# Six of the eight token tiles of an output product taken in three pairs, by seven products of half-size blocks of the weight

**Profile.** One profiled execution on the slowest core, in us unless ns is written; L12 is line 12 of the kernel. 1 busy time (PEld: TensorE's weight loads), 2 busy tenths in 40 slices (PEclk: granted clock), 3 DMA queues, 4 the chain that ended last, 5 costly groups with the idle time before them and its releaser, 6 DMA issues.

```text
span 1366.9 us, 18767 instructions
## 1 busy us (share of the span) xinstructions
PE 1351.1 (99%) x6462; PEld 1126.6 (82%) x6462; DVE 788.5 (58%) x1258; ACT 644.4 (47%) x1326; POOL 567.4 (42%) x399
## 2 busy tenths in 40 slices
PE   8999999999999999999999999999999999999998
PEld 6788888888888888888888888888888888888786
DVE  4773438346543835877656575755644442997632
ACT  7544544543444455345445445544544553533421
POOL 4243435345443534654434445344333544454000
PEclk9999999999999999999999999999999999999999
DMA  6132232324232323454442535345343354966421
GB/s 194 51 85 57 74 78 80 95 48 130 72 85 72 85 78 65 145 174 145 114 145 68 187 110 131 98 129 174 95 143 96 93 190 166 333 210 201 178 98 57
DMA packets 210462, 165.02 MB, mean 121 GB/s; under 512 B 32400, under 2 KB 186544, under 8 KB 210368
## 3 DMA queue, kind: packets, MB, share of 16 engines
q1 hardware_dynamic: 210224, 163.75, 40.5%
q10 hardware_dynamic: 144, 0.07, 0.0%
HBM read 117.41 MB, written 40.08 MB: 115 GB/s over the span
## 4 chain that ended last, share of the span: by engine, by line
PE 92%; DVE 3%; ACT 2%; issue 2%; SPq 1%; DMA 0%; DVEq 0%; POOLq 0%; POOL 0%; ACTq 0%
PE proj L1242 69%; PE side L1187 3%; PE proj L1187 2%; PE side L1287 2%; PE side L1266 2%; PE side L1343 2%; PE side L1352 2%; PE proj L1168 2%; PE side L1168 2%; PE side L1275 1%; PE side L1315 1%; PE side L1348 1%; PE side L1298 1%; PE side L1360 1%; PE side L1319 1%
## 5 line engine op out<-in xcount | busy, mean ns | idle before, releaser
L1080 POOL TENSOR_TENSOR w_lo<-raw,w_hi 128x512 fp32r<-128x512 f32 x161 | 236.1, 1468 | 413.5 <-ACT w_hi L1454 413.4
L1242 PE MATMUL proj<-hi_T,w_hi 128*128 128x512 f32 x832 | 338.2, 406 | 2.6 <-ACT snap L1472 1.6
L1242 PE MATMUL proj<-hi_T,w_lo 128*128 128x512 f32 x832 | 325.2, 391 | 0.0
L1242 PE MATMUL proj<-lo_T,w_hi 128*128 128x512 f32 x832 | 324.1, 390 | 0.0
L1242 PE MATMUL proj<-hi_B,w_hi 128*128 128x512 f32 x624 | 254.0, 407 | 4.8 <-ACT b_sb L1516 2.6
L1242 PE MATMUL proj<-hi_B,w_lo 128*128 128x512 f32 x624 | 244.3, 391 | 0.0
L1242 PE MATMUL proj<-lo_B,w_hi 128*128 128x512 f32 x624 | 243.8, 391 | 0.0
L1080 POOL TENSOR_TENSOR w_lo<-s_sb,w_hi 128x512 fp32r<-128x512 f32 x104 | 155.9, 1502 | 150.7 <-ACT w_hi L1454 150.6
L1242 PEld LDWEIGHTS proj<-hi_T,w_hi 128*128 128x128 f32 x832 | 156.4, 188 | 36.6 <-issue 4.0
L1242 PEld LDWEIGHTS proj<-hi_T,w_lo 128*128 128x128 f32 x832 | 156.1, 188 | 34.2
L1242 PEld LDWEIGHTS proj<-lo_T,w_hi 128*128 128x128 f32 x832 | 156.6, 188 | 30.3
(11 more groups left out here) (251 smaller groups left out, 2008.5 us busy)
## 6 DMA issues: line engine op xcount, KB each, us to landing
raw<-w_in SPq DMA_DIRECT2D x95, 512.0 KB, 6.0
m_spill<-stage SPq DMA_DIRECT2D x16, 1024.0 KB, 6.1
chunk<-m_spill SPq DMA_DIRECT2D x32, 512.0 KB, 3.8
gate_spill<-stage SPq DMA_DIRECT2D x8, 1024.0 KB, 4.3
gst<-gate_spill SPq DMA_DIRECT2D x32, 256.0 KB, 3.2
share<-share_spill SPq DMA_DIRECT2D x12, 512.0 KB, 4.8
x_sb<-x_in SPq DMA_DIRECT2D x8, 512.0 KB, 7.9
hm_spill<-stage SPq DMA_DIRECT2D x4, 1024.0 KB, 8.9
```

The costliest lines, as they stand in the source:

```text
L1080: TT(w_lo_ring[k % RING][:], src, w_hi_ring[k % RING][:].bitcast(F32), ALU.subtract).then_inc(lo_pool, 1)
L1242: mm = pe.matmul(acc(p, which), w[:, kt, :], m[:, kt, :], start=(first and kt == 0 and w is wh and m is h_hi[b]), stop=(kt == 3 and w is w ...
```

**Timings so far.**

- time, median of 3 runs: 1370.34 us (1368.57 to 1371.71)
- time of the profiled execution: 1368.68 us
- span of the profiled execution: 1366.9 us
- PE busy: 1351.1 us (99%)
- DVE, ACT, POOL busy: 788.5, 644.4, 567.4 us (58%, 47%, 42%)
- PE busy, 1260 to 1280 us and 1280 to 1300 us: 19.22 and 19.54 us of 20
- PE busy, 1300 to 1340 us: 40.00 us of 40
- DVE busy, 1260 to 1280, 1280 to 1300, 1300 to 1320 us: 16.59, 12.03, 5.66 us of 20
- POOL busy, same stretches: 0.82, 1.12, 1.10 us of 20
- DMA share and rate, 1260 to 1280 us: 0.87, 318 GB/s
- DMA share and rate, 1280 to 1300 us: 0.18, 60 GB/s

**Reference program.**

```python
merged = jax.nn.sigmoid(g_m) * branch_m + jax.nn.sigmoid(g_a) * branch_a
y = merged @ w_out.astype(x.dtype)
return x + rmsnorm(y, post_w)
...
y = xf * lax.rsqrt(jnp.mean(xf * xf, axis=-1, keepdims=True) + NORM_EPS) * w.astype(jnp.float32)
```

**Modification.** Token tiles 0 and 1 stay as they are (`YD = 2`). Tiles 2 to 7 become three more pairs, of kind `y`, that go through the seven products. Their stationary operands are the blocks of `merged` and their sums S1 to S4, through the same ring; their moving operands are `out_hi` and `out_lo` (B11, B21, B22) and four new blocks T1 to T4, differences of 512x512 blocks of `w_out`. For these, the blocks of `w_out` are loaded again, VectorE subtracts, ScalarE writes the high parts, and the low parts are written by GpSimd (T1) and VectorE (T2, T3, T4); T4 and T3 are split behind the first product of the first pair. The results of a pair are put together in `y_sb` and squared, multiplied by the weight (and by one half, which the split of `merged` carried before) and added to `x` there. `x` is loaded over the parts of `merged` that are no longer used. Semaphores are shared to make room for the new ones.

```diff
+
+    NY = NM + (NT - YD) // 2
+    pairs += [Pair("y", i, Tile("y", 0, YD + 2 * i), Tile("y", 0, YD + 2 * i + 1)) for i in range(NY - NM)]
+    seq += plan_products(NM, NY - NM)
...
+    for b, at in (("T1", no[last, "P7"] + 1), ("T2", NK), ("T4", NK), ("T3", NK + 1)):
+        sp_late[at].append(("block_in", b))
...
+        t_at = {"T1": (A_H + BLOCKS.index("T3") * BLK, A_H + (len(BLOCKS) + BLOCKS.index("T3")) * BLK),
+                "T3": (A_H + BLOCKS.index("T4") * BLK, A_H + (len(BLOCKS) + BLOCKS.index("T4")) * BLK),
+                "T2": (A_H + BLOCKS.index("B22") * BLK, A_H + (len(BLOCKS) + BLOCKS.index("B22")) * BLK),
+                "T4": (A_S + 8192, A_S + 16384)}
+        t_less = {b: at(f"t_less_{b}", [P, 4, HALF], F32, t_at[b][0]) for b in ("T1", "T3")}
+        t_sum = {b: at(f"t_sum_{b}", [P, 4, HALF], F32, v[1]) for b, v in t_at.items()}
+        t_hi = {b: at(f"t_hi_{b}", [P, 4, HALF], F32R, v[0]) for b, v in t_at.items()}
+        t_lo = {b: at(f"t_lo_{b}", [P, 4, HALF], F32R, v[1]) for b, v in t_at.items()}
+
+        y_sb = [at(f"y_sb{i}", [P, DM], F32, A_S + i % 2 * 4096 if i < YD else A_W + (i - YD) % 4 * 4096) for i in range(NT)]
...
@@ -642,12 +663,32 @@
             i = SUMS.index(name)
             eng.wait_ge(s12_done if i < 2 else s34_done, 2 * p + i % 2 + 1)
 
+        def blocks_of(p):
+
+            if pairs[p].kind == "y":
+                first, second = (merged[:, :, q.part * P:(q.part + 1) * P] for q in pairs[p].tiles)
+            else:
+                first, second = raw[p % 2][:, 0, :, :], raw[p % 2][:, 1, :, :]
+            return first[:, 0:4, :], first[:, 4:8, :], second[:, 0:4, :], second[:, 4:8, :]
+
+        def moving(p, b, kt):
+
+            if pairs[p].kind != "y":
+                return h_hi[b][:, kt, :], h_lo[b][:, kt, :]
+            if b in t_hi:
+                return t_hi[b][:, kt, :], t_lo[b][:, kt, :]
+            row, columns = (kt if b == "B11" else 4 + kt), half_of(b == "B22")
+            return out_hi[row // 2][:, row % 2, columns], out_lo[row // 2][:, row % 2, columns]
+
+        def block_wait(eng, b):
+
+            eng.wait_ge(block_low if b == "T1" else block_lo, {"T1": 1, "T2": 1, "T4": 2, "T3": 3}[b])
+
...
@@ -862,6 +917,19 @@
                     sp.wait_ge(pe_prod, no[NM - 1, ("P1", "P2", "P6", "P5")[i]] + 1)
                     sp.dma_start(out_raw[i][:], w_out[2 * i * P:(2 * i + 2) * P, :].rearrange("(k p) c -> p k c", p=P)
                                  ).then_inc(out_in[i], 16)
+                elif what == "block_in":
+                    b = it[1]
+                    w = {(k, c): w_out[k * HALF:(k + 1) * HALF, half_of(c)].rearrange("(k p) s -> p k s", p=P)
+                         for k in range(2) for c in range(2)}
+                    if b == "T4":
+                        sp.wait_ge(mg_done, 16)
+                    else:
+                        sp.wait_ge(pe_prod, no[NM - 1, {"T1": "P7", "T3": "P4", "T2": "P3"}[b]] + 1)
+                    first, less = {"T1": (w[0, 1], w[0, 0]), "T3": (w[0, 1], w[1, 1]), "T2": (w[1, 1], None),
+                                   "T4": (w[1, 0], None)}[b]
+                    sp.dma_start(t_sum[b][:], first).then_inc(block_in[b], 16)
+                    if less is not None:
+                        sp.dma_start(t_less[b][:], less).then_inc(block_in[b], 16)
                 elif what == "post_in":
                     sp.wait_ge(pe_prod, no[KT - 1, WHOLE] + 1)
                     sp.dma_start(pw_sb[:], post_w.partition_broadcast(P)).then_inc(pw_in, 16)
...
-                        g.wait_ge(m_ms, h + 1)
-                        TT(mrs[:], msq[:, h % 2], halfneg[:], ALU.pow).then_inc(m_rs, 1)
-            for t in range(NT):
-                g.wait_ge(y_ms, t + 1)
-                TT(yrs[:, t:t + 1], ysum[:, t:t + 1], halfneg[:, 0:1], ALU.pow).then_inc(y_rs, 1)
+                        g.wait_ge(mean_sq, MS_M + h + 1)
+                        TT(mrs[:], msq[:, h % 2], halfneg[:], ALU.pow).then_inc(root, 1)
+            def y_root(i):
+                t = i if i < YD else i + 1 - 2 * ((i - YD) % 2)
+                g.wait_ge(mean_sq, MS_Y + i + 1)
+                TT(yrs[:, t:t + 1], ysum[:, t:t + 1], halfneg[:, 0:1], ALU.pow).then_inc(root, 1)
+
+            def block_low_part(b):
+                g.wait_ge(block_hi, ("T1", "T2", "T4", "T3").index(b) + 1)
+                if b == "T1":
+
+                    g.wait_ge(block_sum, 2)
+                TT(t_lo[b][:], t_sum[b][:], t_hi[b][:].bitcast(F32), ALU.subtract).then_inc(block_low, 1)
+
+            def y_parts(p):
+
+                add(p, "S1")
+                add(p, "S2")
+
+
+            g.wait_ge(mg_lo, 4)
+            y_parts(NM)
+            for k in range(NK, NK + LEAD + 1):
+                if not low_dve[k]:
+                    low(k)
+            y_root(0)
+            block_low_part("T1")
+            y_root(1)
+            for i in range(2, YD):
+                y_root(i)
+            for k in range(NK, len(seq)):
+                if NK + LEAD < k + LEAD < len(seq) and not low_dve[k + LEAD]:
+                    low(k + LEAD)
+                p, name = seq[k]
+                if name == "P5" and p < NY - 1:
+                    y_parts(p + 1)
+                if name in ("P4", "P3") and p < NY - 1:
+                    y_root(YD + 2 * (p - NM) + (name == "P3"))
+            for i in range(NT - 2, NT):
+                y_root(i)
 
 
         @block.tensor
...
@@ -1214,6 +1315,8 @@
                     whole_tile(p, wh, wl)
                     return
                 b, which = PRODUCTS[name][1:]
+                if p >= NM and b in t_hi:
+                    block_wait(pe, b)
                 if p == NP and name in ("P1", "P2"):
                     pe.wait_ge(pa_done, 5 if name == "P1" else 6)
                 if name == "P1" and p >= 2:
@@ -1238,10 +1341,10 @@
                         pe.wait_ge(h_ready[b], kt + 1)
                     elif p == NP and kt % 2 == 0:
                         pe.wait_ge(hm_lo, hm_lo_no[b, kt // 2])
-                    for w, m in ((wh, h_hi[b]), (wh, h_lo[b]), (wl, h_hi[b])):
-                        mm = pe.matmul(acc(p, which), w[:, kt, :], m[:, kt, :],
-                                       start=(first and kt == 0 and w is wh and m is h_hi[b]),
-                                       stop=(kt == 3 and w is wl), skip_group_check=True)
+                    mh, ml_ = moving(p, b, kt)
+                    for i, (w, m) in enumerate(((wh, mh), (wh, ml_), (wl, mh))):
+                        mm = pe.matmul(acc(p, which), w[:, kt, :], m, start=(first and kt == 0 and i == 0),
+                                       stop=(kt == 3 and i == 2), skip_group_check=True)
                 mm.then_inc(pe_prod, 1)
 
             def gate_tokens(half):
@@ -1424,8 +1527,10 @@
                     product(k)
                 for kt in HT2_ORDER if k == 1 else ():
                     second_half(kt)
-            for t in range(NT):
+            for t in range(YD):
                 output_tile(t)
+            for k in range(NK, len(seq)):
+                product(k)
 
 
         @block.scalar
...
+                A(merged_hi[t % 2][:, rows_, :], merged[:, rows_, t * P:(t + 1) * P], ACT.Copy, scale=0.5).then_inc(mg_hi, 1)
 
             def y_squares(t, half):
                 act.wait_ge(pe_y, 2 * t + half + 1)
                 if t or half:
-                    act.wait_ge(ysq_done, 2 * t + half)
+                    act.wait_ge(row_sq, SQ_Y + 2 * t + half)
                 A(y_junk[:], y_slot(t)[:, half_of(half)], ACT.Square, scale=DM ** -0.5,
-                  accum_out=ysq[:, t, half:half + 1]).then_inc(ysq_done, 1)
+                  accum_out=ysq[:, t, half:half + 1]).then_inc(row_sq, 1)
+
+            def pair_squares(p, name):
+
+                j, half, done = {"P2": (0, 0, c11_done), "P7": (1, 1, c22_done), "P4": (1, 0, c21_done),
+                                 "P3": (0, 1, c12_done)}[name]
+                t = pairs[p].tiles[j].part
+                act.wait_ge(done, p + 1)
+                squares[0] += 1
+                act.wait_ge(row_sq, SQ_Y + squares[0] - 1)
+                A(y_junk[:], y_sb[t][:, half_of(half)], ACT.Square, scale=0.5 * DM ** -0.5,
+                  accum_out=ysq[:, t, half:half + 1]).then_inc(row_sq, 1)
+
+            squares = [2 * YD]
+
+            def block_high(b):
+                act.wait_ge(block_sum, ("T1", "T2", "T4", "T3").index(b) + 1)
+                A(t_hi[b][:], t_sum[b][:], ACT.Copy).then_inc(block_hi, 1)
 
             def square(t):
                 act.wait_ge(x_in[t], 16)
                 if t:
-                    act.wait_ge(x_sq, t)
-                A(tmp[0][:], x_sb[:, t, :], ACT.Square, scale=DM ** -0.5, accum_out=ssq[:, t:t + 1]).then_inc(x_sq, 1)
+                    act.wait_ge(row_sq, t)
+                A(tmp[0][:], x_sb[:, t, :], ACT.Square, scale=DM ** -0.5, accum_out=ssq[:, t:t + 1]).then_inc(row_sq, 1)
 
             def first_high(kt):
```

(216 more changed lines are left out.)

65 lines of the change are left out of this document (26 added, 39 removed).

**After the run.** Change in run time: +0.73%.

The changed kernel took 1380.52 us (median of 6 runs, 1375.74 to 1382.66) against 1370.38 us of the kernel before in the same comparison: a ratio of 1.0073, with a 95% interval of 1.006 to 1.0086, so 10.1 us slower. Its profiled execution took 1380.47 us with a span of 1378.7 us.

A forecast was written before the change was run, and what follows sets the result against it. The prediction took TensorE to bound the kernel, with no idle time from 1300 to 1340 us. Its terms, -8.2 + 8 + 0.8 + 1.4, gave about 2 us slower; it forecast no change, 1371 us, range 1364 to 1375.

The forecast's parts named there:

- 0.8 us for a snap: In the last new pair, between P7 and P4, the snap has no neighbour to hide it: 0.8 us added.
- The saving of 8.16 us on TensorE: Pairs behind token tile 1: 84 matmuls instead of 96, 19.04 us instead of 21.76 each, so three pairs save 8.16 us.
- The waits of 7 to 9 us at the seam: First new pair: TensorE waits about 2 to 3.5 us ahead of P6 (T2) and about 5 ahead of P7 (T3).
- some 2.3 us each: VectorE's chain from about 1294 us: differences and low parts of 2048 columns, priced from 1.22 us for 1024 columns.
- the rows that the forecast used: Profile rows of operation durations by shape, from which it priced GpSimd's S1, S2 and low parts at 1.3 to 1.5 us each.
- The tail, 1.4 us longer: At the kernel's end, an addition of 0.69 and a residual pass of 1.29 us, less overlap: about 1.4 us more.
- The likeliest case at no change: Whole kernel: 1371 us, chosen although the sum gave about 2 us slower; chance of within 0.2%: 0.45.
- their worst order: The seam's waits were said to be priced in the least favourable order, the reason for forecasting no change instead of 2 us slower.
- The strongest way to the other side: At the seam, VectorE not held by the first root and blocks split in time: 2 us of waits, 1366 us.

**Why the prediction was wrong.**

The forecast was no change, 1371 us, with 1364 to 1375 us as its range; the kernel took 1380.52 us, 10.1 us more than before. **The main cause is the splitting of the four blocks T1 to T4 at the seam, behind token tile 1, where TensorE had only two products to do meanwhile. It cost 14.6 us on TensorE's path (a wait of 6.5 us ahead of P6, which needs T2, one of 3.8 us ahead of P7, which needs T3, and 4.4 us of half clock behind them), and with that splitting left out, but the blocks loaded, the kernel took 1365.80 us, 14.7 us less than the changed kernel and 5.5 us less than the one before.**

The forecast added up 8.2 us saved against 8 us of waits, 0.8 us for a snap and 1.4 us of tail, 2 us slower in all. The traces have 7.9 us saved against 10.3, 0.8 and 2.3 us and 4.4 us of half clock, 9.9 us slower. Two steps of it failed: each operation of VectorE and GpSimd was priced at what it takes when the other engine does not meet it, and a wait of TensorE was priced at its own length.

- *The saving of 8.16 us on TensorE* held. From the first matmul behind tile 1 to the start of the last one, the kernel before took 65.05 us for six tiles; with the splitting left out the three pairs took 57.96 us, 7.1 us less, with the wait of 0.8 us between P7 and P4 of the last pair, forecast too, already in it.
- *The waits of 7 to 9 us at the seam* were forecast at the right place and for half of the right reason. They were 10.3 us. VectorE was held until 1293.95 us, as forecast, though the load of `x` came 0.9 us after the root of tile 0 and released it. What failed is the price of VectorE's chain behind it, "some 2.3 us each": the differences did take 2.28 to 2.29 us, but the low part of T2 took 6.60 us, because it stood until GpSimd's low part of T1 was over, 4.4 us. T2 was put at 1303 to 1305 us and came at 1309.34, T3 with P7's own low part at 1314 to 1315.5 and came at 1320.3. With GpSimd's low part of T1 left out, T2's low part took 2.29 us, the waits were 1.5 and 5.2 us, a little under the forecast, and the kernel took 1375.95 us: some 4.6 of the 10.1 us are this collision. The sign of it stood in the rows that the forecast used: GpSimd's low part of one shape took 1.29 us in one group and 1.47 in the mean in another.
- *The half clock behind the waits*, 4.4 us in the trace, is missing from the sum altogether, without a reason given. It stays when the collision goes: with T1's low part left out there were still 2.5 us of it behind the wait of 5.2 us. With matmuls of no use put into both waits the granted clock stayed at 1.00 and the kernel took 1378.11 us, 2.4 us less, though P6 and P7 had to wait as long as before; from the start of P7 to the last matmul it took 47.21 us instead of 49.95.
- *The tail, 1.4 us longer*: from the start of the last matmul to the end of the span it grew from 6.1 to 8.4 us, 2.3 us. Mis-sized, in part because the last two roots took 1.46 and 0.93 us beside passes of VectorE, where a root took 0.55 before.
- *"The likeliest case at no change", as the waits were priced at their worst order*, was the wrong way to lean. The sum without it came out 2 us slower, and it was not a worst case: each operation had its duration from rows in which the other engine was mostly out of its way.
- *The strongest way to the other side* was that VectorE would not be held by the first root: 1366 us. With the residual of tile 0 moved behind T2's low part VectorE did start the differences 5.5 us earlier, but P7 started only 2.2 us earlier and the kernel took 1378.05 us. 2.0 us went into new collisions with GpSimd and 1.2 us into the residual's new place.

The Trainium skill has both behaviours. Its page "SBUF — State Buffer", in the section "Who interferes with whom", says that a VectorE instruction with two SBUF inputs contends with a GpSimd instruction that reads SBUF, and that the pair of ports which the two share is "an exclusive lock". The traces agree: VectorE's 2.29 us, then 4.37 us of GpSimd, then 2.15 us of VectorE, one behind the other. Its page "TensorE: Matmul & The Clock Gate", in the section "Part 1: The HAM clock gate", says that the clock falls to 1.2 GHz when TensorE has been idle and comes back with work. The windows agree, with 0.50 behind the waits of 6.5 and 3.8 us and 1.00 throughout where the waits were filled; behind a wait of 1.5 us, with T1's low part left out, the clock had not fallen.

What was not tried is an order of the seam in which GpSimd and VectorE never meet, with all of the work kept; whether the change could gain in such an order is open. Once T1's low part was gone P7 still waited 5.2 us, and 2.5 us of half clock followed.

**What to carry to other kernels.**

A scheme that saves matmuls needs its operands prepared, and where that preparation starts behind the last work that could hide it, the part of its chain that the first products do not cover is on TensorE's path, here 10.3 us behind the 5.4 us of two products: add up that chain on each engine up to the first product that needs it, before counting the matmuls saved. Elementwise operations with both inputs in SBUF on VectorE and GpSimd at the same time are to be priced as a queue, the sum of both, not side by side (here 6.60 us instead of 2.29); a duration in the trace that is two or three times that of the same shape elsewhere is how it looks. A wait of TensorE of several microseconds is to be priced with the half clock that can follow it, here 4.4 us on 10.3 us of waits.

**What the runs showed of the hardware that was not expected.**

- Of two operations that collide, the one issued later, if only by 0.04 us, stood for the whole of the rest of the other: GpSimd's 128x2048 subtraction showed 6.62, 6.72 and 6.46 us in three kernels, always the rest of VectorE's difference and then 4.4 to 4.5 us.
- The smallest operation suffers as much as a large one: an inverse root of one column on GpSimd, 0.55 us by itself, showed 2.61 us beside VectorE's differences.
- The clock's answer was not the same to two waits of nearly the same length: behind 3.3 us of waiting ahead of P6, with the residual moved, the windows still show 1.00; behind 3.8 us ahead of P7 in the changed kernel they show 0.50. With T1's low part left out, 5.2 us ahead of P7 brought 0.50 as well.
